# First half of the key and value map ahead of the convolution blocks, on x without its root, in a decoder block on 8 cores

## What was changed

The first key and value chunk (channel blocks 0 to 3) moves to the front of `ORDER`, and is worked on x times its gain without the root; the second follows after the sixth convolution block, on the same `h_raw`, and ScalarE multiplies the root in by token when it stores keys and values. For this the roots of all 256 tokens are also computed by token, by two products with 2 columns each, after the fourth convolution block; the far tokens' h is no longer made. x of blocks 0 to 3 comes whole (near and far) with the weights of the first chunk: blocks 0 and 1 in a transfer each (runs of 3104 bytes a partition), 2 and 3 in one. The gate weights of the first convolution block, near x of blocks 4 to 7 and the vectors follow in one transfer. The constant products between parts go. The shares of taps, products and sums by chunk are shifted, and the load of the own x, which waits for the products' sums, is issued eight chunks later. Left out of the diff: the SBUF addresses, semaphore names and the two more input tensors.

```diff
@@ -54,7 +54,7 @@
 CHUNK = 2048
 FG = FF // HN
 UP_ORDER = [2 * q + e + FG * kh for q in range(FG // 2) for kh in range(2) for e in range(2)]
-ORDER = ([("conv", c) for c in range(KC - 2)] + [("kv", n) for n in range(2)] + [("q", n) for n in range(4)]
+ORDER = ([("kv", 0)] + [("conv", c) for c in range(KC - 2)] + [("kv", 1)] + [("q", n) for n in range(4)]
          + [("conv", c) for c in range(KC - 2, KC)] + [("gate", n) for n in range(8)] + [("attn_out", n) for n in range(4)]
          + [("conv_out", n) for n in range(4)] + [("out", n) for n in range(4)] + [("up", n) for n in UP_ORDER]
          + [("down", n) for n in range(FC // 2)])
...
@@ -86,12 +85,12 @@
 CONV_BANK = (4, 6, 2, 4, 6, 2, 4, 6)
-TAP_STEPS = {2: 8, 3: 8, 4: 8, 5: 6, 6: 4, 7: 5, 8: 4, 10: 1, 11: 4, 12: 1, 13: 6, 14: 6, 15: 6, 16: 6, 17: 6, 18: 6, 19: 5}
+TAP_STEPS = {3: 8, 4: 8, 5: 8, 6: 6, 7: 7, 8: 6, 10: 2, 11: 4, 12: 2, 13: 6, 14: 6, 15: 6, 16: 6, 17: 6, 18: 6, 19: 3}
 PROD_BLOCKS = (2, 3)
-PROD_STEPS = {3: 11, 4: 11, 5: 11, 6: 16, 7: 13}
-SUM_STEPS = {6: 0, 7: 1}
+PROD_STEPS = {4: 11, 5: 11, 6: 11, 7: 16, 8: 13}
+SUM_STEPS = {7: 0, 9: 1}
 V_N1, V_CB, V_CG, V_CNB, V_N2, V_GQ, V_GK, V_TAP = 0, KC, 2 * KC, 3 * KC, 4 * KC, 5 * KC, 5 * KC + 1, 5 * KC + 2
@@ -106,11 +105,14 @@
+F_X = HN
+F_N1 = F_X + 2 * P
+N_BLOCK = F_N1 + KC
 HALF_NEAR = NEAR // 2
-E_GATE, E_X, E_N1 = 0, CHUNK // 4, CHUNK // 4 + HALF_NEAR
-E_SECOND = E_N1 + KC
-E_GATE2, E_X2 = E_SECOND, E_SECOND + CHUNK // 4
-E_VEC = E_X2 + HALF_NEAR
+E_X = CHUNK // 2
+E_VEC = E_X + HALF_NEAR
 E_TAB = E_VEC + N_VEC
 N_EARLY = E_TAB + N_TAB
...
@@ -195,16 +196,25 @@
         y_sq = sb("y_sq", 196, [P, KC, P])
         c_act = sb("c_act", 200, [P, KC, P])
-        early = sb("early", 195.5, [P, N_EARLY])
-        first_gate = [early[:, e0:e0 + CHUNK // 4].rearrange("p (k n) -> p k n", k=KC // 2) for e0 in (E_GATE, E_GATE2)]
+        early = sb("early", 197.625, [P, N_EARLY])
+        first_gate = early[:, 0:E_X].rearrange("p (k n) -> p k n", k=KC)
         vec = early[:, E_VEC:E_VEC + N_VEC]
         tb = early[:, E_TAB:E_TAB + N_TAB]
-        x_near = [early[:, e0:e0 + HALF_NEAR].rearrange("p (k t) -> p k t", k=KC // 2) for e0 in (E_X, E_X2)]
+        x_near = early[:, E_X:E_VEC].rearrange("p (k t) -> p k t", k=KC // 2)
+        pieces = [w_raw[slot] for slot in (0, SLOTS - 1)]
+        piece = [t[:, 0:2 * N_BLOCK].rearrange("p (k n) -> p k n", k=2) for t in pieces]
+        kv_piece = [t[:, :, 0:F_X] for t in piece]
+        x_piece = [t[:, :, F_X:F_N1] for t in piece]
...
@@ -314,13 +324,21 @@
         @block.sync
         def _(sp):
-            sp.dma_start(early[:, 0:E_SECOND], x_early[:, 0:E_SECOND]).then_inc(s_early, 16)
-            sp.dma_start(early[:, E_SECOND:], x_early[:, E_SECOND:]).then_inc(s_second, 16)
-            sp.dma_start(w_raw[0][:, CHUNK // 2:], wts[0][:, CHUNK // 2:]).then_inc(s_landed[0], 16)
-            for i in range(1, N_CHUNKS):
-                if i == 2:
+            sp.dma_start(pieces[0][:, 0:N_BLOCK], x_first[:, 0:N_BLOCK]).then_inc(s_early, 16)
+            sp.dma_start(pieces[0][:, N_BLOCK:2 * N_BLOCK], x_first[:, N_BLOCK:]).then_inc(s_next, 16)
+            sp.dma_start(pieces[1][:, 0:2 * N_BLOCK], x_second).then_inc(s_second, 16)
+            sp.dma_start(early[:, :], x_early).then_inc(s_third, 16)
+            sp.dma_start(w_raw[1][:, CHUNK // 2:], wts[1][:, CHUNK // 2:]).then_inc(s_landed[1], 16)
+            for i in range(2, N_CHUNKS):
+                if i == 4:
                     sp.dma_start(x_far[:, :, :], x_rest).then_inc(s_far, 16)
-                if i == AT["gate", 0]:
+                if i == SLOTS - 1:
+                    sp.wait_ge(s_used, 1)
+                    sp.wait_ge(s_raw, KC)
+                    sp.wait_ge(s_xsq, 3)
+                    sp.wait_ge(s_xsqf, 2)
+                if i == AT["attn_out", 0]:
                     sp.wait_ge(s_prods, 2)
                     sp.dma_start(x_own[:, :], x).then_inc(s_own, 16)
...
@@ -353,17 +371,13 @@
             for n in (4, 2):
                 if n == 4:
-                    pool.wait_ge(s_xsq, 3)
+                    pool.wait_ge(s_xsqf, 3)
                 else:
                     pool.wait_ge(s_far_sum, 1)
                 lo, hi = x_sq_far[:, 0:n * HALO], x_sq_far[:, n * HALO:2 * n * HALO]
                 pool.tensor_tensor(lo, lo, hi, ALU.add).then_inc(s_far_sum, 1)
             pool.wait_ge(s_far_sum, 2)
             pool.tensor_tensor(x_ss[:, 0:HALO], x_sq_far[:, 0:HALO], x_sq_far[:, HALO:2 * HALO], ALU.add).then_inc(s_far_ss, 1)
-            pool.wait_ge(s_gained, KC)
-            pool.wait_ge(s_xrs, 2)
-            rs = x_rs[:, 0:HALO].unsqueeze(1).broadcast_to([P, KC, HALO])
-            pool.tensor_tensor(h_t[:, :, 0:HALO], h_far[:, :, :], rs, ALU.mult).then_inc(s_hfar, 1)
...
@@ -399,32 +413,41 @@
             constant_products(WARM_UP)
+            def first_kv():
+                for k in range(KC // 2):
+                    if k < 3:
+                        pe.wait_ge((s_early, s_next, s_second)[k], 16)
+                    pe.wait_ge(s_raw, k + 1)
+                    for b, t in ((PREV, prev), (OWN, own)):
+                        mm = pe.matmul(ps[:, b, :], h_raw[:, k, t], kv_piece[k // 2][:, k % 2, :], start=k == 0, stop=False)
+                mm.then_inc(s_used, 1)
             def first_conv():
-                w = w_raw[0][:, :].rearrange("p (s k n) -> p s k n", s=2, k=KC)
-                pe.wait_ge(s_early, 16)
+                w = w_raw[1][:, :].rearrange("p (s k n) -> p s k n", s=2, k=KC)
+                pe.wait_ge(s_third, 16)
                 for k in range(KC):
-                    if k == KC // 2:
-                        constant_products(FILL)
-                        pe.wait_ge(s_second, 16)
                     pe.wait_ge(s_raw, k + 1)
-                    mm = pe.matmul(ps[:, 4, 0:CONV_IN], first_gate[k // 4][:, k % 4, :], h_raw[:, k, :], start=k == 0, stop=k == KC - 1)
+                    mm = pe.matmul(ps[:, 4, 0:CONV_IN], first_gate[:, k, :], h_raw[:, k, HALO:2 * P], start=k == 0, stop=k == KC - 1)
                 mm.then_inc(s_gt0, 1)
-                constant_products(FILL)
-                pe.wait_ge(*landed(0))
+                pe.wait_ge(s_landed[1], 16)
                 for k in range(KC):
                     if k == 4:
                         pe.wait_ge(s_xss, 1)
-                        pe.matmul(ps[:, 0, HALO:2 * P], mean_w[:, :], x_ss[:, HALO:2 * P], start=True,
+                        pe.matmul(ps[:, 2, HALO:2 * P], mean_w[:, :], x_ss[:, HALO:2 * P], start=True,
                                   stop=True).then_inc(s_xms, 1)
-                    mm = pe.matmul(ps[:, 5, 0:CONV_IN], w[:, 1, k, :], h_raw[:, k, :], start=k == 0, stop=k == KC - 1)
+                    mm = pe.matmul(ps[:, 5, 0:CONV_IN], w[:, 1, k, :], h_raw[:, k, HALO:2 * P], start=k == 0, stop=k == KC - 1)
                 mm.then_inc(s_used, 1)
             def conv(i, c):
                 pe.wait_ge(*landed(i))
+                if c == 5:
+                    pe.wait_ge(s_xrt, 2)
                 if c >= 3:
                     pe.wait_ge(s_glu, c - 2)
...
@@ -434,7 +457,7 @@
                         if c == 2 and s == 0:
                             pe.wait_ge(s_hT, k + 1)
-                        rhs = h_raw[:, k, :] if c == 1 else h_t[:, k, HALO:2 * P]
+                        rhs = h_raw[:, k, HALO:2 * P] if c == 1 else h_t[:, k, HALO:2 * P]
                         mm = pe.matmul(ps[:, CONV_BANK[c] + s, 0:CONV_IN], w[:, s, k, :], rhs,
                                        start=k == 0, stop=k == KC - 1)
...
@@ -602,9 +625,13 @@
                         first_conv()
                     else:
                         conv(i, n)
-                    if n == 2:
+                    if n == 3:
+                        pe.wait_ge(s_glu, 3)
                         pe.wait_ge(s_far_ss, 1)
-                        pe.matmul(ps[:, 1, 0:HALO], mean_w[:, :], x_ss[:, 0:HALO], start=True, stop=True).then_inc(s_xms, 1)
+                        for b, t in ((PREV, prev), (OWN, own)):
+                            mm = pe.matmul(ps[:, 3, 2 * b:2 * b + 2], x_ss[:, t], mean_w[:, 0:2], start=True, stop=True)
+                        mm.then_inc(s_xms, 1)
                     if n == KC - 2:
                         turn_k()
                         turn_q(0)
@@ -612,9 +639,11 @@
                         scores(0)
                 if kind == "kv":
                     if n == 0:
-                        pe.wait_ge(s_hfar, 1)
-                    whole_chunk(i, n, [(PREV, prev), (OWN, own)])
+                        first_kv()
+                    else:
+                        pe.wait_ge(s_gained, KC // 2)
+                        whole_chunk(i, n, [(PREV, prev), (OWN, own)], h_raw)
                 if kind == "q":
                     if n % 2 == 0:
...
@@ -703,21 +732,29 @@
             act.activation(stat[:, 8:9], mean_w[:, 0:1], ACT.Sqrt).then_inc(s_tables, 1)
```

(104 more changed lines are left out.)

## The computation

```python
h   = rmsnorm(x, norm1_g)                      # x: 1024 tokens x 1024 channels, float32
q, k, v, conv_in, gate_logits = split(h @ w_in)   # 1024 | 256 | 256 | 2048 | 2048 columns
q, k = rope(rmsnorm(q, q_norm_g)), rope(rmsnorm(k, k_norm_g))
y_attn = sliding_window_sink_attention(q, k, v, sinks) @ w_attn_out   # window 128: own and previous block
a, gt = split(conv_in)
y = causal_depthwise_conv(a * sigmoid(gt), conv_w, 31 taps) + conv_b
y_conv = silu(layernorm(y)) @ w_conv_out
merged = sigmoid(gate_A) * y_attn + sigmoid(gate_B) * y_conv
x = x + merged @ w_out
x = x + square(relu(rmsnorm(x, norm2_g) @ w_up)) @ w_down
# rmsnorm(x, g) = x * rsqrt(mean(x*x over channels) + 1e-6) * g
```

## The kernel as it stood

| | before |
|---|---|
| median of 3 runs | 270.6 us |
| the profiled execution: its own time / span of its slowest core | 270.2 us / 268.6 us |
| busy share of the span: TensorE, VectorE, ScalarE, GpSimd | 98%, 62%, 33%, 3% |
| granted TensorE clock, all cores | 1.0 |
| DMA | 72.89 MB, mean 271 GB/s |
| waits of TensorE in the whole span | 1.5 us for h_raw, 1.4 us for mean_w at the start, 0.4 us for x_ss |
| constant products after the first x landed (chain that ended last) | 1.44 us and 1.11 us |
| second transfer of `early` (733.5 KB), issue to landing | 8.4 us |

### Its profile

One profiled execution on the slowest core, in us unless ns is written; L12 is line 12 of the kernel. 1 busy time (PEld: TensorE's weight loads), 2 busy tenths in 40 slices (PEclk: granted clock), 3 DMA queues, 4 the chain that ended last, 5 costly groups with the idle time before them and its releaser, 6 DMA issues.

```text
span 268.6 us, 4690 instructions; the slowest of 8 cores (267.3 to 268.6 us)
## 1 busy us (share of the span) xinstructions
PE 262.6 (98%) x1898; PEld 171.4 (64%) x1898; DVE 165.3 (62%) x427; ACT 88.0 (33%) x212; POOL 7.5 (3%) x22
## 2 busy tenths in 40 slices
PE   6899999999999999999999999999999999999995
PEld 6899984445965555444444459999999953333343
DVE  0568797789999998549122020332428598888563
ACT  2235967943578884246100023100000000000040
POOL 2003022000000000000000000000000000000000
PEclk9999999999999999999999999999999999999999
DMA  6999999927999999999999999999989989000002
GB/s 153 369 328 353 331 303 331 293 83 227 317 329 355 332 349 342 348 343 350 345 349 343 311 334 326 340 356 356 326 294 317 307 304 314 17 0 1 0 2 78
DMA packets 10677, 72.89 MB, mean 271 GB/s; under 512 B 1184, under 2 KB 1440, under 8 KB 2208
## 3 DMA queue, kind: packets, MB, share of 16 engines
q1 hardware_dynamic: 10368, 71.35, 79.0%
q10 hardware_dynamic: 288, 1.25, 1.4%
HBM read 72.07 MB, written 0.52 MB: 270 GB/s over the span
## 4 chain that ended last, share of the span: by engine, by line
PE 92%; DMA 2%; DVE 2%; ACT 1%; POOL 1%; issue 0%; ACTq 0%
PE ps L386 36%; PE ps L540 21%; PE ps L577 16%; PE ps L438 8%; PE ps L556 3%; DMA early<-x_early 2%; PE ps L475 2%; PE ps L504 2%; PE ps L413 1%; PE ps L489 1%; PE ps L398 1%; POOL x_sq_far L360 1%; DVE h_t L1002 1%; DVE x_rs L992 0%; PE ps L422 0%; PE ps L524 0%
## 5 line engine op out<-in xcount | busy, mean ns | idle before, releaser
L386 PE MATMUL ps<-w_raw,h_t 128*128 128x512 f32 x128 | 57.1, 598 | 0.0
L540 PE MATMUL ps<-hn_tr,w_raw 128*64 128x128 f32 x1024 | 56.6, 273 | 0.0
L540 PEld LDWEIGHTS ps<-hn_tr,w_raw 128*64 128x64 f32 x1024 | 55.8, 137 | 1.0 <-issue 0.9
L1048 DVE SCALAR_TENSOR_TENSOR y<-glu,early,y 128x128 f32<-128x128 f32 x180 | 51.3, 358 | 0.4 <-ACT y L740 0.4
L386 PEld LDWEIGHTS ps<-w_raw,h_t 128*128 128x128 f32 x128 | 23.6, 190 | 28.8 <-issue 28.5
L577 PE MATMUL ps<-w_raw,a_tr 128*64 128x512 f32 x56 | 27.6, 592 | 0.0
L438 PE MATMUL ps<-h_t,w_raw 128*128 128x158 f32 x192 | 26.4, 298 | 0.0
L577 PE MATMUL ps<-t_buf,forms 128*64 128x512 f32 x56 | 26.3, 592 | 0.0
L438 PEld LDWEIGHTS ps<-h_t,w_raw 128*128 128x128 f32 x192 | 26.0, 190 | 0.5 <-issue 0.5
L1199 DVE TENSOR_TENSOR a_pos<-a_pos,rs_b 128x512 f32<-128x512 f32 x8 | 5.5, 692 | 27.4 <-ACT a_pos L871 27.4
L577 PE MATMUL ps<-w_raw,forms 128*64 128x512 f32 x56 | 21.5, 592 | 0.0
(11 more groups left out here) (168 smaller groups left out, 281.3 us busy)
## 6 DMA issues: line engine op xcount, KB each, us to landing
w_raw<-wts SPq DMA_DIRECT2D x65, 1024.0 KB, 15.4
row<-rows ACTq DMA_DIRECT2D x1, 1096.0 KB, 13.3
early<-x_early SPq DMA_DIRECT2D x1, 733.5 KB, 8.4
early<-x_early SPq DMA_DIRECT2D x1, 576.0 KB, 6.3
w_raw<-wts SPq DMA_DIRECT2D x1, 512.0 KB, 9.2
x_own<-x SPq DMA_DIRECT2D x1, 512.0 KB, 4.7
x_far<-x_rest SPq DMA_DIRECT2D x1, 392.0 KB, 11.6
out<-x SPq DMA_DIRECT2D x1, 256.0 KB, 2.2
```

What stands on the lines that cost most here:

```text
L386: mm = pe.matmul(ps[:, b, :], lhs[:, k, t], w[:, k4, :], start=k == 0, stop=k == KC - 1)
L540: mm = pe.matmul(ps[e * HD:(e + 1) * HD, g % 4, b * P:(b + 1) * P], w[:, k4, c0:c0 + HD], hn_tr[:, k, :], start=k == 0 and b == 0, stop=k ...
L1048: dve.scalar_tensor_tensor(out=y[:, c, :], in0=glu[:, c, j:j + P], scalar=vec[:, V_TAP + c * TAPS + j:V_TAP + c * TAPS + j + 1], in1=y[:, ...
```

## On the chip

The kernel now needs 1.1% more time.

The changed kernel takes 273.8 us (median of 4 runs) against 270.65 us before; the ratio is 1.011, 95% interval 1.009 to 1.014. One of the four runs of each kernel took much longer (322.6 us before, 295.6 us after, the latter with two cores at 0.90 of the clock), and the ratio leaves these out. The prediction was 266.8 us. The start went better than forecast, and then TensorE stood still once, for 3.5 us, and worked at half its clock for about 7 us behind it.

The account below looks back on a forecast made before the run. TensorE, busy 98% of the span, was taken to bound the kernel. From 270.6 us, 4.5 us of gross gain came off and 0.8 us of waits on VectorE came back: about 266.8 us, range 265.4 to 269.2.

Parts of the forecast that it names:

- The start: TensorE's first 16 us: the key and value half replaces constant products and waiting; first product about 0.5 us earlier.
- The 3.6 us of losses: TensorE's first convolution block, 7.51 to 15.85: about 3.6 us of constant products and waiting for x and weights, expected gone.
- 0.5 us of earlier start: First product on x: the first piece is 388 KB instead of 576 KB, so it should start about 0.5 us earlier.
- the 4.5 us of gain: Gross gain at the sixth convolution block: about 4.5 us, ending near 65.5 instead of 70.1.
- the 0.5 us by which the third and fourth convolution blocks were to come late: Named against the gain at the start: the third and fourth blocks may come some 0.5 us late.
- 70.1 us for the old order: Where the prediction put the end of the sixth convolution block before the change, against near 65.5 after it.
- The transfers: First key and value half: 6.9 us of work on 1.55 MiB landing in pieces, so TensorE eats more slowly than transfers deliver.
- The 0.4 us stall on the far squares goes too: TensorE's wait on the far squares in the old order: claimed to vanish, saving 0.4 us.
- The waits on VectorE: TensorE waiting at the query turn, the scores or the sixth block for the token roots: 0.5 to 1 us subtracted.
- The strongest way to the other side: Gate chunks: VectorE stays in its chain, TensorE waits about 1.5 us in each of five, ending near 272 us.

## Review

### Why the prediction was wrong

It forecast 266.8 us, 1.4% faster, from four steps: TensorE saves its losses of the first 16 us; the transfers keep up; the 0.4 us stall on the far squares goes; and 0.5 to 1 us come back as waits on VectorE. The kernel took 273.8 us, 1.1% slower. Three things in the sum itself were off. The 3.6 us of losses, 0.5 us of earlier start and 0.4 us of stall make the 4.5 us of gain already, and the 0.5 us by which the third and fourth convolution blocks were to come late is named and not taken off. Its 70.1 us for the old order is the end of the seventh block, not of the sixth, and the first pieces are 1552 KB, which is 1.52 MiB and not 1.55.

**The main cause.** TensorE waited 3.5 us for the sums of the far tokens' squares and then worked at half clock for about 7 us, which made two convolution blocks take 11.6 us instead of 8.8 on the slowest core. Together that is 6.3 us, more than the 5.2 us of lead that the new order had won by then. That such a wait costs this much was tested on another chip, with the sums made late on purpose by 4.7 us of other work on GpSimd. TensorE then waited 3.3 to 4.1 us. A kernel with the same lateness, where the products that use the sums stand two blocks later, had no wait and was 6.3 us faster on the cores with the higher clock, 3.7 us on the others and 3.4 us in its time (310.2 against 313.6 us, the kernel before being at 313.6 there). The split into 3.5 us of standing still and 2.8 us of half clock is that of the first chip, where the clock is 1.00 before and behind the dip. On the other chip the clock without a wait is 0.81, and behind the wait two blocks took 10.5 to 12.1 us against about 10.6, so the dip cost at most 1.5 us.

**The start: right, and slightly under-sized.** The forecast was a first product at about 7.0 us instead of 7.51, and 4.1 us of lead from the start, without the stall below. The first product ran at 5.85 us: the 388 KB transfers landed 4.6 us behind their issue, against 6.3 us for the 576 KB before. The half of keys and values took 8.08 us for 6.9 us of work. The lead where the third convolution block starts was 4.4 us.

**The transfers: right.** The slowest core shows no wait of TensorE for the pieces; on others it waited up to 1.3 us for x times its gain in the first products, and on two it waited for weights, 0.4 and 0.9 us in all.

**"The 0.4 us stall on the far squares goes too": this step failed.** It read that stall as something that the old order had, and dropped it. The row said that these sums came last for TensorE already before, with no slack at all, and their chain had moved (squares on ScalarE, three adds on GpSimd): ScalarE now takes the far squares behind the third block's glu, at 28.6 instead of 21.7 us, while TensorE wants the sums at 31.4, a block later but 5.2 us ahead of its old pace. From the squares' start to the sums took 3.3 us before (21.7 to 24.9); added to 28.6 that is 31.9. So the chain fitted to within 0.5 us, and only with the adds as fast as before. The first add then took 4.40 us instead of 1.22. The forecast had no term for this wait, nor for the low clock behind it.

**What held the add.** It ran beside VectorE's taps and ended 0.9 us behind the last of them; the taps ran at full pace. The same unedited kernel on another chip had an add of 1.01 us, with a tap beside it stretched to 1.16 us, no wait of TensorE, and was 0.5% faster than the kernel before (302.65 against 304.8 us). With VectorE made to stand back the add took 1.01 us, but on that same chip, where it took 1.01 us anyway. That VectorE held it off is what these rows fit; no run made and took away the 4.40 us on one chip, and why the add lost on one chip and not on the other stays open. The Trainium skill, page "SBUF — State Buffer", section "Who interferes with whom", says that a VectorE instruction with two SBUF inputs and a GpSimd instruction that reads SBUF contend, and that the order of issue decides which of the two blocks the other. The taps and the add are such instructions, and the stretched tap (1.16 us instead of 0.34) agrees. The first chip shows more: its add lost to all the remaining taps, and not to one.

**The waits on VectorE: not seen.** The forecast took off 0.5 to 1 us for TensorE waiting at the query turn, the scores or the token roots. The page after has none of these, but by then the kernel was 2.1 us behind the old pace instead of ahead. On the chip with the clock near 0.88, with the token sums late, TensorE had none either. At full clock, with the lead kept, it wasn't tried.

**The strongest way to the other side** was seen in VectorE's chain through the gates. That was the wrong place: the loss lay in one wait at 31.4 us, and the forecast had no price for a drop of the clock.

**The sum with its missing terms.** Against the kernel before: -5.2 us of lead, +3.5 of wait, +1.0 for the token sums' own products (0.99 us; at full clock the old one took 0.46, and the old order has it behind it in that lead) and +2.8 for two blocks at half clock make +2.1 us. The seventh block does start 2.1 us later (67.78 against 65.68), and so does VectorE's last add to the output (268.00 against 265.89). The span is 3.0 us longer; the last 0.9 us lie in the store of the output behind that add and aren't explained. Without the 3.5 us of wait and the 3.3 us that the half clock added (2.8 and 0.5) the time would be 267.0 us: so much for the rest of the forecast, but this is arithmetic. What was measured without the wait, at the lower clock, is 0.5% (the changed kernel itself) and 0.8% (with the token sums late) faster than before, against the forecast 1.4% at full clock.

### What to carry to other kernels

When a change moves work earlier, list every small chain that feeds it from the side (here three adds on GpSimd) with its finish and its new deadline. A chain that already shows as a short wait has no slack; a stall "that goes too" needs its own sum. Where the clock is otherwise full, price a wait of TensorE of some 3.5 us at up to 6.3 us on the slowest core: the wait, and half clock behind it. Where the clock is 0.81 anyway, waits of 3.3 us cost 3.7 us in all. And don't fill a wait with constant products and read the difference as the price of the clock: the products can raise the clock for what follows. Don't let TensorE depend on a GpSimd add that runs beside a back-to-back stream of VectorE instructions with two SBUF inputs; put the consumer later, which here cost nothing.

### What the runs showed of the hardware

- GpSimd's add of 392 elements took 1.01 us alone, 1.22 us in the kernel before, and 4.40 us when it lost to VectorE's taps; which of the two wins wasn't set by when they start, to the 0.01 us that the traces resolve: same start against the taps, opposite outcome on two chips, and one outcome for all eight cores of each.
- When GpSimd won, VectorE's tap took 1.16 us instead of 0.34, and the two behind it 0.75 and 0.51.
- Behind 16 constant products (4.34 us) the granted clock was 1.00 for most of the next two convolution blocks, which took 9.0 to 9.35 us; without them it was 0.81 and they took 10.64 us, on the same chip.
- Behind a wait of 3.5 us the granted clock was 0.50, and it came back after 6 to 7 us of work on one core and so much earlier on another that two blocks took 11.60 and 10.51 us. On the latter it was still 1.00 from 35 to 36 us, with the wait over, and fell only then. The slowest core is one of the three with the longest dip.
- Memsets of 3968 and 1426 elements on GpSimd took 3.40 to 3.41 and 1.29 us on all eight cores beside VectorE's taps, so none was held off for long.
- The same kernel before took 270.65, about 304.9 and 313.6 us on three chips, with mean clocks of 1.00, 0.88 and, on the slower cores, 0.85.
